# Background steps of TensorE offered after every half piece of weights

## What was changed

`tick` takes a step for every two denominators in place of one, and is called twice for each piece. On ScalarE, VectorE and GpSimd both calls follow the same split, with nothing issued between them. In TensorE's `project` and `project_pair` one call comes in the middle of a piece's products and one at its end; in `two_tiles` both come at the end.

```diff
     def tick(self):
+
         n, d = self.rate
         self.beat += n
-        while self.beat >= d:
-            self.beat -= d
+        while self.beat >= 2 * d:
+            self.beat -= 2 * d
             self.step()
@@ proj
         for _ in range(2 * n_tiles):
             self.ahead()
+            self.tick()
             self.used += 1
             self.tick()
@@ project
                             t = self.mm(out, l[:, o:o + 128], xhi[:, k, :], start=False, stop=last)
+                    if j == 0:
+                        self.tick()
                 t.then_inc(*self.done("used", p, also=[("acc", *tag)] if last else ()))
                 self.tick()
@@ project_pair
                         t = self.mm(b[f].t[:, 0:256], l[:, o:o + 128], m.xhi[:, k, :], start=False, stop=k == 15)
+                    if j == 1:
+                        self.tick()
                 also = [("acc", *tag, half)] if i == 3 else []
```

## The computation

```python
z = (u @ w_in)                                   # big projection
def _gated_delta(q, k, v, beta, log_decay):      # layer 3, eight heads
    L = jnp.where(tril & ~eye, jnp.einsum('bhncd,bhnsd->bhncs', kb, kc) * decay, 0.0)
    sol = lax.linalg.triangular_solve(L + eye, rhs, left_side=True, lower=True, unit_diagonal=True)
    ...
def _hgrn2(q, f_logit, i, lb):                   # layer 3, eight more heads
    intra = jnp.einsum('bhtd,bhsd,bhtsd->bhts', qn, kn, decay)
    ...
def _nsa_mixer(u, w_in, ...):                    # layer 4: three attentions, gated
    o = gates[..., 0:1] * o_cmp + gates[..., 1:2] * o_slc + gates[..., 2:3] * o_win
    return o.astype(u.dtype) @ w_out
def _swiglu(u, w_gu, w_down):
    gate, up = jnp.split(u @ w_gu, 2, axis=-1)
    return (jax.nn.silu(gate) * up) @ w_down
```

## Baseline

| | |
|---|---|
| time before, median of three | 3396.32 us (3396.16 to 3399.85) |
| profiled execution: own time, span | 3400.43 us, 3398.6 us |
| TensorE busy | 3331.5 us, 98% of the span |
| VectorE, ScalarE, GpSimd busy | 1985.3 us (58%), 1567.8 us (46%), 61.7 us (2%) |
| chain that ended last, by engine | TensorE 92%, VectorE 4%, ScalarE 2%, issue 1% |
| granted TensorE clock, mean | 0.996 |
| DMA, mean over the span | 174 GB/s |

### Profiler output for the unedited kernel

How to read it: one execution, slowest core, us unless ns; L and a number is a source line. 1 busy time by engine, 2 the same in 40 slices (tenths; PEclk the granted TensorE clock), 3 DMA queues, 4 the chain that set the end, 5 groups by cost and what they waited for, 6 DMA issues and landing times.

```text
span 3398.6 us, 40637 instructions
## 1 busy us (share of the span) xinstructions
PE 3331.5 (98%) x16752; PEld 2809.8 (83%) x16752; DVE 1985.3 (58%) x2605; ACT 1567.8 (46%) x2164; POOL 61.7 (2%) x62
## 2 busy tenths in 40 slices
PE   9999999999999999999999999999999999999998
PEld 8888888888888888778888888888887788888887
DVE  5875665566756756665444444564667644444455
ACT  4573453454543544454444444453455544434443
POOL 0000000000001010000000000000000000000000
PEclk9999999999999999999999999999999999999999
DMA  6455445455543434445545555455323455555544
GB/s 253 161 197 196 162 163 189 168 188 187 184 156 112 149 116 146 152 180 187 198 176 205 188 183 198 178 213 181 134 100 112 175 187 196 192 192 195 189 175 160
DMA packets 83352, 592.50 MB, mean 174 GB/s; under 512 B 9248, under 2 KB 9760, under 8 KB 12512
## 3 DMA queue, kind: packets, MB, share of 16 engines
q1 hardware_dynamic: 80880, 576.24, 46.5%
q0 software_dynamic: 2288, 13.67, 1.1%
HBM read 587.77 MB, written 2.10 MB: 174 GB/s over the span
## 4 chain that ended last, share of the span: by engine, by line
PE 92%; DVE 4%; ACT 2%; issue 1%; DMA 0%; POOL 0%; POOLq 0%; SPq 0%; ACTq 0%; DVEq 0%
PE ps L2618 90%; DVE wlo L1437 1%; ACT whi L625 1%; PE ps L3425 1%; DVE l L2253 0%; PE ps L2763 0%; ACT sq L635 0%; PE ps L3400 0%; DVE xres L1719 0%; DVE l L1800 0%; DVE l L1799 0%; DVE xx L1573 0%; DVE l L1816 0%; PE ps L2853 0%; DMA raw<-in_ev_in 0%
## 5 line engine op out<-in xcount | busy, mean ns | idle before, releaser
L1437 DVE TENSOR_TENSOR wlo<-raw,whi 128x1024 fp32r<-128x1024 f32 x1091 | 1310.5, 1221 | 901.3 <-ACT whi L625 899.7
L2618 PE MATMUL ps<-whi,xx 128*128 128x512 f32 x5184 | 1649.6, 394 | 16.0 <-DVE xx L1573 5.9
L625 ACT ACTIVATE whi<-raw 128x1024 fp32r<-128x1024 f32 x1091 | 1131.0, 1055 | 902.1 <-PE ps L2618 794.5
L2618 PEld LDWEIGHTS ps<-whi,xx 128*128 128x128 f32 x5184 | 975.9, 188 | 222.6 <-issue 13.6
L2618 PE MATMUL ps<-wlo,xx 128*128 128x512 f32 x2592 | 1011.3, 390 | 0.0
L2618 PE MATMUL ps<-xx,whi 128*128 128x512 f32 (+3 forms) x2464 | 779.5, 374 | 3.0 <-DVE xx L1460 2.9
L2618 PE MATMUL ps<-xx,wlo 128*128 128x256 f32 x2160 | 606.9, 281 | 0.0
L2618 PEld LDWEIGHTS ps<-wlo,xx 128*128 128x128 f32 x2592 | 488.3, 188 | 96.8
L2618 PEld LDWEIGHTS ps<-xx,whi 128*128 128x128 f32 (+2 forms) x2464 | 440.6, 186 | 88.4 <-DVE wlo L1437 3.6
L2618 PEld LDWEIGHTS ps<-xx,wlo 128*128 128x128 f32 x2160 | 405.9, 188 | 2.5 <-issue 1.2
L2618 PE MATMUL ps<-whi,fhh 128*128 128x512 f32 x704 | 274.7, 390 | 0.0
(11 more groups left out here) (355 smaller groups left out, 1687.4 us busy)
## 6 DMA issues: line engine op xcount, KB each, us to landing
raw<-in_ffn_gu SPq DMA_DIRECT2D x176, 1024.0 KB, 4.8
raw<-in_ffn_down SPq DMA_DIRECT2D x88, 1024.0 KB, 4.8
raw<-in_ab_in SPq DMA_DIRECT2D x64, 1024.0 KB, 4.8
raw<-in_ev_in SPq DMA_DIRECT2D x63, 1024.0 KB, 4.8
raw<-in_od_in SPq DMA_DIRECT2D x48, 1024.0 KB, 4.8
raw<-in_nsa_in SPq DMA_DIRECT2D x40, 1024.0 KB, 4.8
raw<-in_ev_out SPq DMA_DIRECT2D x16, 1024.0 KB, 4.7
raw<-in_od_out SPq DMA_DIRECT2D x16, 1024.0 KB, 4.8
```

The costliest lines, as they stand in the source:

```text
L625: self.e.activation(m.hi[i % NSPLIT][:, 0:w], m.raw[t % NRAW][:, off:off + w], ACT.Copy).then_inc(*self.up("hi", i))
L1437: self.e.tensor_tensor(m.lo[i % NSPLIT][:, 0:w], m.raw[t % NRAW][:, off:off + w], m.hi[i % NSPLIT][:, 0:w].bitcast(F32), SUB).then_inc(*se ...
L2618: return self.e.matmul(out, l, r, start=start, stop=stop, skip_group_check=True)
```

## Expected

TensorE was taken to bound the kernel, busy 98% of the span and holding 92% of the chain. From 3396.3 us, 6 us won and 2 us lost gave about 3392 us, range 3385 to 3402 us.

## On the chip

Run time stayed within half a per cent, down by 0.21%.

| | before | after |
|---|---|---|
| median of ten runs | 3397.05 us (3394.49 to 3399.85) | 3389.54 us (3386.94 to 3391.89) |
| profiled execution: own time, span | 3400.43 us, 3398.6 us | 3388.39 us, 3386.6 us |
| TensorE busy | 3331.5 us | 3322.5 us |
| granted TensorE clock, mean | 0.996 | 0.998 |

The ratio is 0.9979, 95% interval 0.997 to 0.9988: 7.5 us less, or 0.22%.

What follows compares the result with a forecast made beforehand.

Steps and rivals of the forecast that it cites:

- Main cause: In layer 3's triangular inverse, half a piece, some 1.4 us, between back-to-back steps covers TensorE's 0.69 us wait for ScalarE's copy.
- First term: Layer 3's triangular inverse: of 6.3 us of TensorE's waits on L1233, L2398 and L2393, about 6 us go.
- Second term: Scans of layer 3, attention of layer 4: steps drawn forward wait longer, plus extra switches per broken pair; 2 us lost.
- way to a slower end: Scans and attention: some ten steps moved forward wait up to 1.4 us each for inputs, 14 us lost, about 3404 us.
- Who moves: All engines: ScalarE, VectorE and GpSimd keep their instruction order; only TensorE's moves, and only where the rate is fractional.
- The chances: Time of the whole kernel: faster by over 0.2% 0.30, within 0.2% 0.55, slower by over 0.2% 0.15.

## Review

### Why the prediction was nearly right: one mechanism, two terms mis-sized

The prediction gave 3392 us (3385 to 3402), as 6 us won in layer 3's triangular inverse less 2 us lost elsewhere. Measured: 3389.54 us against 3397.05. The time is in the range, but the two terms were both too small, and their errors partly cancelled.

- **Main cause, as predicted.** At a fractional rate two steps of TensorE's background work stood back to back at the end of a piece, and in the triangular inverse of layer 3 the second needs an answer of ScalarE or VectorE to the first. Half a piece of weights between them, 1.48 us, covers that answer. With the steps at half pieces in the inverse alone, and at the ends of pieces everywhere else, the kernel took 3387.24 us against 3397.5: 10.3 us won, with TensorE's waits for these answers fallen from 6.3 us to 0.3 and the mean granted clock the same (0.9972 and 0.9973). That it is the space between them and not an earlier start is shown by the kernel that drew the pairs apart by putting the second step half a piece later: 3378.81 us, and 8.0 us gained in the inverse by its trace.
- **First term too small.** "About 6 us of them to go" counted the idle time that the wait view shows. A pair gained 1.05 us where the view shows 0.69, less 0.08 for one more switch between small and large products, because the end of the last product ahead of the wait and the start of those behind it lie open too: eight products took 1.05 us with a wait behind them and 0.80 us with other products behind them. Measured: 10.3 us for 6.
- **Second term too small, and in one place.** "2 us lost, a guess" was 5.6 us: with half pieces in layer 4 alone the kernel took 3403.1 us against 3397.5. There steps that come half a piece early wait for VectorE and ScalarE, whose order did not move: in the output product the waits went from 7.2 to 14.5 us, 4.6 of the 7.3 us more at such steps. The other 2.7 us are products of weights waiting for the split of the attention's output, a wait that the prediction did not count (5.5 us before, 8.2 with layer 4 alone changed). The prediction had named this for the scans and the attention as its way to a slower end, with 14 us; the scans did not pay it (9.3 us of waits before, 9.8 after).
- **The sum.** Half pieces in layer 3 alone gave 12.6 us less (3384.88 us), in layer 4 alone 5.6 us more: 7.0 us less together, against 7.5 measured for the whole. The rest of layer 3 gave some 2 us of this (3387.24 us with the inverse alone, 3384.88 with all of layer 3; the two intervals overlap), for which the prediction had no figure. One term was short by about 4 us of gain and the other by about 4 us of loss, so that the sum came within 3 us of the measured time is in part luck.
- **Who moves.** That only TensorE's order changes held: the orders of VectorE, ScalarE and GpSimd are the same in both kernels.
- **The chances.** "Within 0.2%" had 0.55 and "faster" 0.30; the measured 0.22% (0.12% to 0.30%) lies across that border.
- **What the clock has in it.** In the profiled pair, 12.0 us apart, 6.8 us come from time at half clock, of which TensorE had 20.5 us before and 6.8 after. That does not carry the result: over all executions the mean granted clock was 0.9973 before and 0.9978 after, worth about 2 of the 7.5 us. Executions with the same granted clock, 0.998, took 3395.2 us before and 3388.9 after, 6.3 us less. The kernel with half pieces in layer 4 alone had the clock of before (0.9973) and was 5.6 us slower.

### What to carry to other kernels

Where a saturated engine takes side work between the pieces of its main work, two dependent steps in a row cost here, besides the wait for the answer, an open end of the products ahead and an open start of those behind: 1.05 us where the wait view shows 0.69. So put main work between them. Draw such a pair apart by delaying its second step rather than by bringing the first one forward: a step that comes earlier, while its producers stay where they are, may only wait, as in layer 4 here. The delayed form was the faster one (0.9946 of the time before, against 0.9979; at equal granted clock 14.6 us less against 6.3). A change that acts on several stages is best timed stage by stage, as a gain of 12.6 us in one can hide a loss of 5.6 us in another.

### What the runs showed of the hardware

While TensorE had work, the granted clock fell to the lower of its two levels, 1.2 GHz, seven times in the profiles of before and after, for 3.4 us or once 6.8. Each time it fell within an idle gap of TensorE of 1.70 to 2.86 us or at most 1.1 us behind one, but not every gap was followed by a fall. Before, eight products behind a gap of 2.13 us:

```profile
1375.34 2.08 PE L2618 MATMUL ps<-l 128*128 128x128 f32 x8 [2.13 <-ACT l L798]
```

and after, eight products behind a longer one:

```profile
1375.31 1.13 PE L2620 MATMUL ps<-l 128*128 128x128 f32 x8 [3.12 <-ACT l L800]
```

2.08 us against 1.13: the longer gap was not followed by the lower clock. With half pieces in layer 3 alone the same gap was 3.13 us, and the clock did fall 1.1 us behind it; in that run it also fell behind a gap of 1.40 us. A stretch of 3.4 us at half clock costs about 1.7 us, as much as the shortest of the seven gaps, and the half-clock time of one execution went from 3.4 to 20.5 us between these kernels; so two single profiles differed by several microseconds for that alone.
